# Expert slots dealt over the partitions in steps of four

**Profile.** How to read it: one execution, slowest core, us unless ns; L and a number is a source line. 1 busy time by engine, 2 the same in 40 slices (tenths; PEclk the granted TensorE clock), 3 DMA queues, 4 the chain that set the end, 5 groups by cost and what they waited for, 6 DMA issues and landing times.

```text
span 1199.0 us, 16688 instructions
## 1 busy us (share of the span) xinstructions
PE 1086.0 (91%) x6915; PEld 778.2 (65%) x6915; DVE 353.6 (29%) x761; ACT 232.3 (19%) x444; POOL 134.8 (11%) x152
## 2 busy tenths in 40 slices
PE   7999999999999999999999879997777788888875
PEld 6888888897888888878855545554444444444441
DVE  3994306923223242231544421010000000000003
ACT  4103021135222222250021211111111111110114
POOL 2113310002000100000000010111111111111010
PEclk9999999999999999999999979999899989999899
DMA  6771367324755654377347389999999999999984
GB/s 226 252 256 54 102 222 237 122 93 153 243 194 197 219 186 170 137 246 302 160 182 277 138 346 403 416 417 419 417 420 419 422 423 421 421 420 420 419 322 147
DMA packets 48938, 330.89 MB, mean 276 GB/s; under 512 B 8860, under 2 KB 12012, under 8 KB 35424
## 3 DMA queue, kind: packets, MB, share of 16 engines
q1 hardware_dynamic: 31744, 257.65, 54.0%
q0 software_dynamic: 15104, 64.44, 15.7%
q10 hardware_dynamic: 2016, 7.76, 1.6%
HBM read 319.77 MB, written 62.11 MB: 318 GB/s over the span
## 4 chain that ended last, share of the span: by engine, by line
PE 66%; DMA 29%; ACT 2%; issue 1%; SPq 1%; DVE 1%; POOLq 0%; ACTq 0%; DVEq 0%
DMA arena<-in_w 25%; PE bank L856 14%; PE bank L679 14%; PE bank L1178 8%; PE bank L1041 5%; PE bank L1203 4%; PE bank L1032 4%; PE bank L952 2%; PE bank L692 1%; PE bank L771 1%; PE bank L845 1%; DMA arena<-in_w_stream 1%; PE bank L871 1%; PE bank L892 1%; ACT arena L1450 1%
## 5 line engine op out<-in xcount | busy, mean ns | idle before, releaser
L1178 PE MATMUL bank<-arena 128*64 128x256 f32 x2048 | 262.4, 413 | 65.5 <-DMA arena<-in_w 64.9
L1178 PEld LDWEIGHTS bank<-arena 128*64 128x64 f32 x2048 | 160.3, 144 | 159.7 <-issue 58.5
L856 PE MATMUL bank<-arena 128*128 128x260 f32 x768 | 173.1, 384 | 0.0
L679 PE MATMUL bank<-arena 128*128 128x260 f32 x768 | 169.9, 383 | 0.0
L679 PEld LDWEIGHTS bank<-arena 128*128 128x128 f32 x768 | 145.4, 190 | 23.0 <-issue 0.5
L856 PEld LDWEIGHTS bank<-arena 128*128 128x128 f32 x768 | 144.1, 190 | 22.4 <-issue 1.2
L1203 PE MATMUL bank<-arena 128*64 128x512 f32 x512 | 115.6, 593 | 3.5 <-DVE arena L2039 3.5
L2033 DVE TENSOR_TENSOR arena<-arena,bank 128x256 f32<-128x256 f32 x32 | 13.5, 422 | 326.5 <-ACT arena L1507 326.5
L635 POOL DMA_INDIRECT y_dram<-arena,scatter_rows x31 | 44.3, 1430 | 384.1 <-ACT arena L1523 350.0
L1203 PEld LDWEIGHTS bank<-arena 128*64 128x64 f32 x512 | 36.7, 136 | 63.4 <-issue 54.4
L1507 ACT ACTIVATE arena<-bank 128x256 f32<-128x256 f32 x32 | 12.3, 384 | 320.5 <-PE bank L1178 320.5
(11 more groups left out here) (341 smaller groups left out, 1083.2 us busy)
## 6 DMA issues: line engine op xcount, KB each, us to landing
arena<-in_w SPq DMA_DIRECT2D x95, 2048.0 KB, 35.9
arena<-in_w_stream SPq DMA_DIRECT2D x56, 512.0 KB, 3.5
out_sample_swa_k<-in_cache_swa_k POOLq DMA_DIRECT2D x8, 2047.0 KB, 10.5
out_sample_swa_v<-in_cache_swa_v POOLq DMA_DIRECT2D x8, 2047.0 KB, 10.2
arena<-in_cache_mem_v SPq DMA_DIRECT2D x8, 512.0 KB, 6.4
arena<-in_w_o SPq DMA_DIRECT2D x2, 2048.0 KB, 15.4
out_sample_swa_k<-in_cache_swa_k POOLq DMA_DIRECT2D x8, 511.0 KB, 6.7
out_sample_swa_v<-in_cache_swa_v POOLq DMA_DIRECT2D x8, 511.0 KB, 6.2
```

Source lines behind the costliest of these rows:

```text
L679: last = pe.matmul(bank[:, 2 * u + h, 0:HALF], ring[u][:, k, :], x[:, k, h * HALF:(h + 1) * HALF], start=k == 0, stop=k == KT - 1)
L856: last = pe.matmul(bank[:, h, 0:HALF], ring[n % 2][:, k, :], xn[:, k, h * HALF:(h + 1) * HALF], start=k == 0, stop=k == KT - 1)
L1178: last = pe.matmul(bank[64 * q:64 * q + CAP, 2 + u, part * FE // 2:(part + 1) * FE // 2], xgT[e // 2 % 2][:, k, 64 * u:64 * u + CAP], w[:, ...
```

**Starting point.**

| what | value |
|---|---|
| time, median of 3 runs | 1198.86 us (1198.21 to 1200.44) |
| span of the profiled execution | 1199.0 us |
| TensorE matmul busy (PE) | 1086.0 us (91%) |
| VectorE busy (DVE) | 353.6 us (29%) |
| ScalarE busy (ACT) | 232.3 us (19%) |
| GpSimd busy (POOL) | 134.8 us (11%) |
| bytes moved by DMA | 330.89 MB, mean 276 GB/s |
| wait for expert weights on the chain that ended last (`DMA arena<-in_w`) | 25% of the span |

**Computes.**

```python
def hier_moe(h, w_grp, b_grp, w_exp, b_exp, w1, w3, w2):
    # Top-1 expert group, then top-2 experts inside it; experts are SwiGLU MLPs
...
    expert = grp[:, None] * EXPERTS_PER_GROUP + top_idx      # (520, 2)
...
    def expert_block(args):
        xb, e = args
        return (jax.nn.silu(xb @ w1[e]) * (xb @ w3[e])) @ w2[e]
...
    ys = yp.reshape(n_blocks * MOE_BLOCK, d)[dest] * w_s[:, None].astype(h.dtype)
    return jax.ops.segment_sum(ys, tok_s, num_segments=n_tok)
```

**Patch.** The slot of rank r was partition r of its expert's 64. Now rank 16 b + a goes to partition 4 a + b: the first 16 tokens of an expert lie on partitions 0, 4, ..., 60, the next 16 on 1, 5, ..., 61, and so on. `hot` is written through a view with that order. One comparison for both choices of a token becomes two, one per choice, and in the second-pass code one becomes ten.

```diff
+            def dealt(x):
+
+                return x.rearrange("p (a b) -> p b a", a=16)
+
+            slots = c["slot"].rearrange("p (b a) -> p b a", a=16)
+
             def add_half(i, half):
...
                 then(dve.tensor_reduce(slotk[0:n, i, :], mrank[0:n, i], AX, ALU.add))
-                TT(hot[:, i], c["slot"].unsqueeze(1).to_broadcast([P, 2, CAP]),
-                   slotk[:, i, :].unsqueeze(2).to_broadcast([P, 2, CAP]), ALU.is_equal).then_inc(s["hot"], 1)
+                for k in range(2):
+                    place = TT(dealt(hot[:, i, k, :]), slots, wide(slotk[:, i, k:k + 1], 2, (CAP // 16, 16)),
+                               ALU.is_equal)
+                place.then_inc(s["hot"], 1)
...
                 dve.wait_ge(s["rtab"], p * 6 - 5)
-                TT(hot, c["slot"].unsqueeze(1).unsqueeze(1).to_broadcast([P, NT, 2, CAP]),
-                   slotk.unsqueeze(3).to_broadcast([P, NT, 2, CAP]), ALU.is_equal).then_inc(s["hot"], 1)
+                for i in range(NT):
+                    for k in range(2):
+                        last = TT(dealt(hot[:, i, k, :]), slots, wide(slotk[:, i, k:k + 1], 2, (CAP // 16, 16)),
+                                  ALU.is_equal)
+                last.then_inc(s["hot"], 1)
```

**Effect.** The kernel now needs 0.85% more time.

The changed kernel takes 1210.11 us (median of 4 runs, 1209.34 to 1213.06) against 1199.65 us (4 runs of the kernel before beside it). The ratio is 1.0085, 95% interval 1.0065 to 1.0106: slower by 10 us. The profiled execution spans 1207.8 us, 1199.0 us before.

What follows compares the result with a forecast made beforehand. Weight transfers were taken to bound the expert stage. From 1199 us, 5 us less lag and 1 us off the last store, with the comparisons hidden, gave 1199 - 6 = 1193 us, range 1185 to 1201.

Steps and rivals of the forecast that it cites:

- The expert stage is bounded by weight transfers, and rows share their engines: From about 782 us: weight transfers bound the stage at 422 GB/s; gathers and stores on an engine delay its weight loads.
- The tail shows an uneven load, a lag of up to 9 us: 1140 to 1170 us: equal queues would land the 1166 us load near 1157; lag up to 9 us, 5 counted.
- If consecutive partitions go to one engine, filled slots crowd on the first engines today: Gathers and stores: filled slots, a little over half of the 64, crowd on the first engines under this condition.
- The dealing spreads the rows: 5 us off the lag and 1 us off the last store: End of kernel: spreading filled slots gains 5 us of lag and perhaps 1 us on the last store's 8.32 us.
- The extra comparisons stay hidden: Slot placing: comparison goes from 0.29 to perhaps 0.6 us, hidden because the first gather waits for a store landing at 691.01.
- The way to the other side: rows dealt to engines one by one, so that steps of four crowd them on half; about 1206 us: Gathers and stores: rows even today, crowded on half the engines after, lag doubled, about 1206 us; slower overall had 0.16.

Runs made afterwards that it cites:

- runs of eight: Kernel before with only the constant table reordered: rank r on partition 16 (r modulo 4) + r // 4, about eight filled then eight empty slots; 1220.88 us, ratio 1.0173.

**Why the prediction was wrong.**

The main cause: the partition on which a slot lies decides which of the sixteen transfer engines moves its row, and the dealing in steps of four puts the filled slots of every accumulating store, about half of the 64, on eight of the engines. The traces show it: in all 37 stores whose records join into sixteen whole chains, rows 2e, 2e + 1, 2e + 32 and 2e + 33 lie on one chain, and the dealing puts the first 32 ranks of an expert on the even e alone. By an estimate from this and the routing each of the eight engines moves 106 to 120 stored rows in the stage and each of the others 9 to 22, at 0.327 us a row. The eight fall behind in every weight load too, because they move their part of each load besides: the lag rose from 2.5 us at the 16th load to 16.3 at the last. At the end of the expert stage eight of the sixteen landings of the last weight load came 28 us after the other eight, the last of them 10.0 us later than before the change, and the kernel took 1210.1 us, not 1199.7. With the new order written into the constant table alone, and every instruction as before, it took 1209.4 us; with the new instructions and the old order, 1202.9 us (ratio 1.0006, interval 0.9990 to 1.0022; the kernel before took 1200.8 us beside these two).

- *The expert stage is bounded by weight transfers, and rows share their engines.* Right. With no rows gathered or stored the kernel took 1170.9 us against 1202.3: the 8 MB of rows cost 31 us.
- *The tail shows an uneven load, a lag of up to 9 us.* Right in size: the last landing came 8.7 us after the mean of the sixteen. Right in cause too: without rows that was 2.5 us.
- *If consecutive partitions go to one engine, filled slots crowd on the first engines today.* This step failed. It was put as a condition, no row supported it, and it carried the forecast's sign. The condition holds, as the chains show, but only for two partitions of a store and four of a gather, and the crowding does not follow: the first 32 partitions of a store already lie on all sixteen engines. By the count from the routing each engine moved 36 to 93 stored rows before. The uneven tail fitted the crowding, but fitted any other uneven assignment as well. The landings of each load, which are in the trace of the kernel before, speak against it: two of the last load's come 8 us after the mean of the sixteen and one 13 us before it, not half against half. Its size speaks against it too. Crowding on half of the engines makes a gap of 28 us, as the changed kernel shows; the kernel before had no such gap. In its place: the dealing itself crowds the stores (9 to 120 rows on an engine). The gathers it evened, from 30 to 105 rows on an engine to 54 to 78. But the gathered rows are only a third of the rows' time (1040 x 0.159 = 165 us of 499).
- *The dealing spreads the rows: 5 us off the lag and 1 us off the last store.* This fell with that step. The lag rose by 7.6 us, and the median landing of an accumulating store went from 8.9 to 9.1 us.
- *The extra comparisons stay hidden.* Right: 0.41 us for two instead of 0.29 for one, and no difference that can be measured with the old order.
- *The way to the other side: rows dealt to engines one by one, so that steps of four crowd them on half; about 1206 us.* Rows dealt one by one is not what the chains show, but the crowding on half of the engines is what happened to the stores, and it decided the outcome, at 1210 us. The lag did about double (8.7 to 16.3 us). These 7.6 us are near the 7 us that 1206 stands for; the other 2.4 of the 10.0 us are a later mean of the sixteen landings.

What stays open: a packet's record does not name its engine, so the two assignments rest on the chains, and these come out whole for 37 of 186 stores only. The estimates made from them give the pattern and not every size: halfway through the stage, at the 48th of 97 weight loads, lags of 5.8, 2.5, 7.9 and 12.4 us for the kernel before, ranks laid 5 partitions apart, the dealing, and filled slots in runs of eight, where 3.7, 2.9, 8.4 and 11.0 us were measured. Why the kernel before lags less than that was not tried. The two late engines and the early one of its last load, 8.2 and 8.7 us after the mean and 13.0 us before it, stand beside 10.0, 12.1 and 11.9 in the estimate. The same count goes most of the way to why the runs of eight lost 20 us and the dealing 10. Four engines are then loaded by gathers and stores both, the lag at the last load is 21.0 us instead of 16.3, and the engines ahead stand waiting for loads to be issued, so that the mean landing comes 6.6 us later too. Whether it is the direction, the adding or the 64 rows instead of 128 that puts the stores on the engines in another way than the gathers was not tried.

**What to carry to other kernels.**

Where small transfers share the engines with a stream that bounds the kernel, as here, what counts is the time of the rows on the most loaded engine, not their sum: with the same 8.08 MB the kernel took 1198 to 1221 us by nothing but the order of the slots. Take the time of a row from the records of its own kind: here the median of all rows, 0.167 us, hid that gathered rows take 0.159 us and stored ones 0.327. Before rows are dealt out to even the load, find from the separate landings of one transfer whether the engines are uneven, in which pattern, and whether the gap has the size that the suspected crowding would make. A constant table that permutes the slots, with the instructions untouched, is a cheap experiment for it.

**What the hardware showed that was not expected.**

- The engines' lag accumulates over the stage instead of being made good at each load: in the changed kernel from 2.5 us at the 16th load to 16.3 us at the last. The ten weight places let the fast engines run ahead, and the mean DMA share stays at 1.00 to 1.01 until 1140 us and hides the gap until then.
- Two kinds of indirect transfer split their rows over the engines differently. In the 37 stores of 64 slots that come out whole, rows 2e, 2e + 1, 2e + 32 and 2e + 33 share a chain; in 64 gathers of 128 slots, runs of four partitions on one engine leave 96 of 3,941 rows on another chain. By an estimate from this and the routing the dealing leaves the gathers even, at 54 to 78 rows on an engine, and the stores at 9 to 22 on eight engines and 106 to 120 on the other eight.
- A stored row, which is added to the sum in memory, holds a transfer engine for 0.327 us and a gathered row of the same 4 KB for 0.159 us.
- Empty slots are not quite without packets: from 690 us on, the trace of the kernel before holds 964 packets of 8 bytes in the GpSimd queue, median 9 ns, as many as the 31 stores have empty slots (31 x 64 - 1020).
